# Key weights as float32 behind the first rows, their cast on VectorE, and ScalarE's first work in another order

## The edit

The key weights come no longer from GpSimd's queue as bf16 after the third slab, but from SyncE's as float32 in two halves behind rows 1, into space that later rows use; VectorE casts each half. SyncE's first loads stand in another order (constants for the decay mask behind the second slab, rotation tables behind the key weights). TensorE multiplies the first pair's keys in two halves of the contraction, with the second pair's transposes between them. ScalarE takes its first functions, casts, squares and affines in another order. Blocks 7 and 11 are scaled on VectorE. GpSimd issues the query weights two pairs earlier and the value weights one pair earlier.

```diff
--- before
+++ after
@@ -23,6 +23,14 @@
 
 PAIR = [(16 + 2 * p, 17 + 2 * p) for p in range(8)] + [(0, 1)] + [(2 * p, 2 * p + 1) for p in range(7, -1, -1)]
 CTX, OWN = 8, 9
+
+
+def scaled_by(s):
+
+    on_dve = (7, 11)
+    if s in on_dve:
+        return "xs_d", on_dve.index(s) + 1
+    return "xs", s + 1 - sum(t < s for t in on_dve)
 
 
 def is_ctx(idx):
@@ -121,7 +129,7 @@
 
 SEMAPHORES = (
 
-    "consts dpn adaf0 adaf1 adaf2 adaf3 wk wq wv wzb wgb wb gate_w wo_w fnw_row gate_row out_a out_b "
+    "consts dpn adaf0 adaf1 adaf2 adaf3 wk0 wk1 wq wv wzb wgb wb gate_w wo_w fnw_row gate_row out_a out_b "
     "xc0 xc1 xc2 xc3 xc4 xc5 xc6 xc7 rope0 rope1 rope2 rope3 rope4 rope5 "
     "slab0 slab1 slab2 slab3 xn0 xn1 xn2 xn3 xn4 xn5 "
 
@@ -130,7 +138,7 @@
 
     "tab_a cast_a sq xs aff_a ksum gtmp ck_sb cv_sb F0 v_sb stf kT_sb qdT_a Fst norm rt_sb sz sig h_sb hh cv0 sza sg esq "
 
-    "tab_d cast_d mod aff_d okey_cs okey_r xmTh gT R0 key_cs key_r R q_cs q_r Fadd PT bn bna var8 mean8 b1 mix_b "
+    "tab_d cast_d mod aff_d okey_cs okey_r xmTh gT R0 wk_d xs_d key_cs key_r R q_cs q_r Fadd PT bn bna var8 mean8 b1 mix_b "
     "cgh_z cgh cgh_h c1 conv t1 scR gate wo_s td res y "
 
     "ms rs kfo gT0 kfc stb kfb qfb Fmul rstd nmr A mix e_part e_ms e_rs"
@@ -275,6 +283,7 @@
         wgb = at(WGB, [128, 8, 1024], BF16)
         wv = at(WB, [128, 8, 1024], BF16)
         wk = at(WGB, [128, 8, 512], BF16)
+        wkf = [at(VB + 16384 + i * 8192, [128, 2048], F32) for i in range(2)]
         xs4 = [at(WGB + 8192 + i * 2048, [128, 1024], BF16) for i in range(4)]
         xc = [at((SZ if i < 4 else WZB - 16384) + i * 4096, [128, 1024], F32) for i in range(8)]
         xso = [at(VB + i * 2048, [128, 1024], BF16) for i in range(16)]
@@ -376,7 +385,8 @@
                     b = tok_banks(idx)[half]
                     empty(b)
                     if not half:
-                        e.wait_ge(S["xs"], 2 * idx + 2)
+                        for s in (2 * idx, 2 * idx + 1):
+                            e.wait_ge(S[scaled_by(s)[0]], scaled_by(s)[1])
                     for k4 in range(4):
                         for c in range(2):
                             k = half * 4 + k4
@@ -406,15 +416,32 @@
                         if c == 15:
                             ins.then_inc(S["g_mm"], 1)
 
+
             tok_t(0)
-            e.wait_ge(S["wk"], 16)
-            for p in range(8):
+            empty(2, 3)
+            modulated(0)
+            e.wait_ge(S["wk_d"], 1)
+            for c in range(2):
+                for k in range(4):
+                    e.matmul(pf(2 + c), lhsT=lhs(0, c, k), rhs=wk[:, k, :], start=(k == 0), stop=False)
+            tok_t(1)
+            e.wait_ge(S["wk_d"], 2)
+            for c in range(2):
+                for k in range(4, 8):
+                    ins = e.matmul(pf(2 + c), lhsT=lhs(0, c, k), rhs=wk[:, k, :], start=False, stop=(k == 7))
+                ins.then_inc(S["okey"], 1)
+                held[2 + c] = (("okey_cs", c + 1),)
+            modulated(1)
+            okey(2, 2)
+            okey(3, 3)
+            tok_t(2)
+            g_acc(0)
+            for p in range(2, 8):
                 modulated(p)
                 okey(2 * p, 2)
                 tok_t(p + 1)
                 okey(2 * p + 1, 3)
-                if p:
-                    g_acc(p - 1)
+                g_acc(p - 1)
             def ksum_acc(c):
                 return e.matmul(pf(2), lhsT=onesb, rhs=kfo[c], start=(c == 0), stop=(c == 15))
 
@@ -758,15 +785,11 @@
 
         def act(e):
 
-            e.wait_ge(S["consts"], 64)
+            e.wait_ge(S["tab_d"], 2)
+            e.activation(out=scT, in_=vT[:, :, 0:2], func=AF.Silu).then_inc(S["tab_a"], 1)
             e.activation(out=tmp16, in_=dlb, func=AF.Exp, scale=-1.0).then_inc(S["tab_a"], 1)
-            e.wait_ge(S["tab_a"], 1)
+            e.wait_ge(S["tab_a"], 2)
             e.activation(out=nlg, in_=tmp16, func=AF.Ln, bias=1.0).then_inc(S["tab_a"], 1)
-            e.wait_ge(S["tab_d"], 4)
-            for t in (kdec, qdec, kdecc[0], kdecc[1], dch, d2048):
-                e.activation(out=t, in_=t, func=AF.Exp, scale=-1.0)
-            e.activation(out=kdeco, in_=kdeco, func=AF.Exp, scale=-1.0).then_inc(S["tab_a"], 1)
-            e.activation(out=scT, in_=vT[:, :, 0:2], func=AF.Silu).then_inc(S["tab_a"], 1)
 
             def cast(i):
                 e.wait_ge(S[f"adaf{i}"], 16)
@@ -775,6 +798,8 @@
                 e.activation(out=adas[i].rearrange("p k c -> p (k c)")[:, 2048:4096], in_=adaf[i][:, 2048:4096], func=AF.Copy).then_inc(S["cast_a"], 1)
 
             def squares(idx):
+                if idx == 4:
+                    e.wait_ge(S["wk_d"], 2)
                 for s in (2 * idx, 2 * idx + 1):
                     i = XC_SLOT[s]
                     e.wait_ge(S[f"xc{i}"], XC_LANDED[s])
@@ -783,6 +808,8 @@
             def scaled(idx):
                 for s in (2 * idx, 2 * idx + 1):
                     i = XC_SLOT[s]
+                    if scaled_by(s)[0] == "xs_d":
+                        continue
                     e.wait_ge(S["rs"], s + 1)
                     e.activation(out=xs(s), in_=xc[i], func=AF.Copy, scale=rsb[i]).then_inc(S["xs"], 1)
 
@@ -801,17 +828,24 @@
                 ins.then_inc(S["aff_a"], 1)
 
             cast(0)
+            e.wait_ge(S["tab_d"], 4)
+            for t in (kdec, qdec, kdecc[0], kdecc[1], dch, d2048):
+                e.activation(out=t, in_=t, func=AF.Exp, scale=-1.0)
+            e.activation(out=kdeco, in_=kdeco, func=AF.Exp, scale=-1.0).then_inc(S["tab_a"], 1)
             cast(1)
+            cast(2)
             e.wait_ge(S["tab_d"], 8)
             e.activation(out=marg, in_=marg, func=AF.Exp).then_inc(S["tab_a"], 1)
-            cast(2)
             squares(0)
             scaled(0)
             cast(3)
+            squares(1)
             affine(0)
-            squares(1)
             scaled(1)
-            for p in range(8):
+            affine(1)
+            squares(2)
+            scaled(2)
+            for p in range(1, 8):
                 squares(p + 2)
                 affine(p + 1)
                 scaled(p + 2)
@@ -1052,7 +1086,15 @@
             e.tensor_copy(out=vT[:, :, 0:11], in_=pf(6)[:, 0:128].rearrange("p (a b) -> p a b", a=8)[:, :, 0:11]).then_inc(S["tab_d"], 1)
             e.memset(neghalf, -0.5)
             e.memset(onesb, 1.0).then_inc(S["tab_d"], 1)
-            e.wait_ge(S["tab_a"], 2)
+
+            def cast(i):
+                e.wait_ge(S[f"adaf{i}"], 16)
+                if i >= 2:
+                    e.wait_ge(S["mod_mm"], i - 1)
+                e.tensor_copy(out=adas[i].rearrange("p k c -> p (k c)")[:, 0:2048], in_=adaf[i][:, 0:2048]).then_inc(S["cast_d"], 1)
+
+            cast(0)
+            e.wait_ge(S["tab_a"], 3)
             f, b = nlg[:, 0:8], nlg[:, 8:16]
             for dst, src, col in ((kdec[:, 0:8], f, 1), (kdec[:, 8:16], b, 0), (qdec[:, 0:8], f, 2), (qdec[:, 8:16], b, 3),
                                   (kdecc[0][:, 0:8], f, 4), (kdecc[0][:, 8:16], b, 0), (kdecc[1][:, 0:8], f, 1), (kdecc[1][:, 8:16], b, 5)):
@@ -1061,16 +1103,8 @@
                 e.tensor_scalar(out=kdeco[:, c, :], in0=b, scalar1=pidx[:, 6 + c:7 + c], scalar2=None, op0=ALU.mult)
             e.tensor_scalar(out=d2048, in0=b, scalar1=2048.0, scalar2=None, op0=ALU.mult)
             e.tensor_scalar(out=dch, in0=nlg, scalar1=128.0, scalar2=None, op0=ALU.mult).then_inc(S["tab_d"], 1)
-            e.wait_ge(S["tab_a"], 3)
+            e.wait_ge(S["tab_a"], 4)
             e.tensor_scalar(out=qdec, in0=qdec, scalar1=0.125, scalar2=None, op0=ALU.mult).then_inc(S["tab_d"], 1)
-
-            def cast(i):
-                e.wait_ge(S[f"adaf{i}"], 16)
-                if i >= 2:
-                    e.wait_ge(S["mod_mm"], i - 1)
-                e.tensor_copy(out=adas[i].rearrange("p k c -> p (k c)")[:, 0:2048], in_=adaf[i][:, 0:2048]).then_inc(S["cast_d"], 1)
-
-            cast(0)
             cast(1)
 
             e.wait_ge(S["dpn"], 16)
@@ -1136,11 +1170,25 @@
                 e.wait_ge(S["okey_cs"], c + 1)
                 e.tensor_tensor(out=k_rb[c % 2], in0=kc, in1=ks, op=ALU.add).then_inc(S["okey_r"], 1)
 
+            def scaled(idx):
+                s = 2 * idx + 1
+                if scaled_by(s)[0] == "xs_d":
+                    e.wait_ge(S["rs"], s + 1)
+                    e.tensor_scalar(out=xs(s), in0=xc[XC_SLOT[s]], scalar1=rsb[XC_SLOT[s]], scalar2=None, op0=ALU.mult).then_inc(S["xs_d"], 1)
+
             affine(0)
+            for part in range(2):
+                e.wait_ge(S[f"wk{part}"], 16)
+                e.tensor_copy(out=wk[:, 4 * part:4 * part + 4, :].rearrange("p k c -> p (k c)"), in_=wkf[part]).then_inc(S["wk_d"], 1)
+            affine(1)
             for p in range(8):
                 okey(2 * p)
-                affine(p + 1)
+                if p:
+                    affine(p + 1)
+                    scaled(p + 2)
                 okey(2 * p + 1)
```

(25 more changed lines are left out.)

## What the kernel has to compute

```python
def reference(x, c, ctx, c_ctx, norm_w, ada_w, ada_b, w_in, ...):
    mod_x = jax.nn.silu(c) @ ada_w[0] + ada_b[0]        # (B, 3D): shift, scale, gate
    sh_x, sc_x, g_x = jnp.split(mod_x[:, None, :], 3, axis=-1)
    xm = rmsnorm(x, norm_w[0]) * (1.0 + sc_x) + sh_x
    cm = rmsnorm(ctx, norm_w[0]) * (1.0 + sc_c) + sh_c  # the same with c_ctx
    parts_x, (qx, kx, vx) = split_heads(xm @ w_in[0], rotary=True)
    parts_c, (qc, kc, vc) = split_heads(cm @ w_in[0], rotary=False)
    s_f, s_b = ctx_final_states(kc, vc, lg[0], lg[1])
    ret_x = bidir_retention(qx, kx, vx, lg[0], lg[1], s_f, s_b)
    y_x = merge_branches(parts_x, ret_x, ...)
    return rmsnorm(x + g_x * y_x, final_norm_w)
```

## Baseline

| what | value |
|---|---|
| time, median of 3 runs | 874.11 us |
| the profiled execution: its time, its span on the slowest core | 873.43 us, 871.4 us |
| spans of the 8 cores | 869.9 to 871.4 us |
| busy share: TensorE, VectorE, ScalarE, GpSimd | 93%, 52%, 45%, 39% |
| chain that ended last: TensorE, DMA | 87%, 6% |
| key weights, median from issue to landing | 16.7 us |

### Profiler output for the unedited kernel

How to read it: one execution, slowest core, us unless ns; L and a number is a source line. 1 busy time by engine, 2 the same in 40 slices (tenths; PEclk the granted TensorE clock), 3 DMA queues, 4 the chain that set the end, 5 groups by cost and what they waited for, 6 DMA issues and landing times.

```text
span 871.4 us, 14972 instructions; the slowest of 8 cores (869.9 to 871.4 us)
## 1 busy us (share of the span) xinstructions
PE 809.0 (93%) x4784; PEld 404.8 (46%) x4872; DVE 452.5 (52%) x1082; ACT 391.0 (45%) x682; POOL 341.5 (39%) x364
## 2 busy tenths in 40 slices
PE   0079999999998999999999999999999999999996
PEld 0045445555554554545444444444444444444443
DVE  2457525787777867758533442344255412333436
ACT  3589746898567555546542122122212221222222
POOL 0136524665667846657310302211153143232333
PEclk9999999999999999999999999999999999999999
DMA  8988952230092000001210755326007170034143
GB/s 255 288 277 181 217 118 92 74 109 11 10 158 55 5 8 5 7 1 25 50 26 10 134 99 90 55 50 98 1 12 134 39 155 1 24 117 149 52 143 144
DMA packets 23425, 75.80 MB, mean 87 GB/s; under 512 B 2859, under 2 KB 9131, under 8 KB 21686
## 3 DMA queue, kind: packets, MB, share of 16 engines
q0 software_dynamic: 5328, 27.27, 19.6%
q1 hardware_dynamic: 18022, 47.59, 17.3%
HBM read 93.72 MB, written 8.39 MB: 117 GB/s over the span
## 4 chain that ended last, share of the span: by engine, by line
PE 87%; DMA 6%; issue 2%; ACT 1%; DVE 1%; POOL 1%; SPq 1%; DVEq 0%; POOLq 0%; ACTq 0%
PE P L350 65%; PE P L719 6%; PE P L742 6%; DMA wt<-ada_w 4%; DMA cm<-rope 2%; PE P L383 2%; PE P L436 2%; PE P L405 2%; PE P L498 1%; PE P L609 1%; PE P L522 1%; PE P L600 1%; PE P L601 1%; PE P L586 0%; PE P L419 0%
## 5 line engine op out<-in xcount | busy, mean ns | idle before, releaser
L350 PE MATMUL P<-xmt,vb 128*128 128x512 bf16 x1252 | 281.1, 379 | 1.5
L350 PEld LDWEIGHTS P<-xmt,vb 128*128 128x128 bf16 x1280 | 124.7, 98 | 149.4
L350 PE MATMUL P<-wt,xmt 128*128 128x512 bf16 x665 | 155.3, 382 | 5.0 <-ACT xmt L799 3.8
L350 PE MATMUL P<-xmt,wt 128*128 128x512 bf16 x490 | 116.0, 379 | 4.5 <-DVE tm L1125 3.4
L1559 POOL TENSOR_TENSOR kz<-tm,wt 128x1024 bf16<-128x1024 f32 x16 | 45.7, 2857 | 160.1 <-DVE wt L1367 160.1
L350 PEld LDWEIGHTS P<-wt,xmt 128*128 128x128 bf16 x688 | 65.7, 98 | 76.6 <-issue 6.2
L350 PEld LDWEIGHTS P<-xmt,wt 128*128 128x128 bf16 x512 | 49.0, 98 | 58.6 <-issue 3.6
L1330 DVE TENSOR_TENSOR wt<-P,wt 128x512 f32<-128x512 f32 x32 | 22.1, 692 | 83.5 <-ACT wt L979 83.5
L979 ACT ACTIVATE wt<-P 128x512 f32<-128x512 f32 x32 | 19.1, 597 | 94.7 <-PE P L350 94.7
L350 PE MATMUL P<-vb,wt 128*128 128x512 bf16 x256 | 59.8, 379 | 0.0
L719 PE MATMUL P<-kz,vb 128*128 128x512 bf16 x250 | 59.5, 379 | 0.3
(11 more groups left out here) (186 smaller groups left out, 1198.2 us busy)
## 6 DMA issues: line engine op xcount, KB each, us to landing
kz<-x SPq DMA_DIRECT2D x24, 512.0 KB, 8.3
wt<-x SPq DMA_DIRECT2D x24, 512.0 KB, 5.2
vb<-w_conv POOLq DMA_DIRECT2D x16, 512.0 KB, 10.1
out<-wt SPq DMA_DIRECT2D x15, 512.0 KB, 3.0
st<-ada_w SPq DMA_DIRECT2D x2, 2048.0 KB, 13.7
wt<-ada_w SPq DMA_DIRECT2D x2, 2048.0 KB, 28.5
vb<-w_mix POOLq DMA_DIRECT2D x8, 512.0 KB, 11.6
cm<-rope SPq DMA_DIRECT2D x33, 64.0 KB, 4.5
```

The source lines that it names most:

```text
L350: ins = e.matmul(pf(b)[:, 0:wid], lhsT=lhs_(k), rhs=rhs_(k), start=(k == 0), stop=(k == 7))
```

## Measured

The kernel needs nearly the same time, 0.32% less.

| | before | with the change |
|---|---|---|
| time, median | 873.95 us | 871.30 us |
| ratio, with 95% interval | | 0.9968 (0.9960 to 0.9976) |
| profiled execution: its time, span of the slowest core | 873.43 us, 871.4 us | 870.91 us, 869.2 us |
| spans of the 8 cores | 869.9 to 871.4 us | 866.4 to 869.2 us |

A forecast was written before the change was run, and what follows sets the result against it. The prediction took the fourth slab's landing to bound the first 70 us, TensorE from about 57 us on. The third pair's 5.7 us, less half a microsecond for new waits, gave 874.1 - 5.2 = 868.9 us, range 866.8 to 871.6.

The forecast's parts named there:

- The slab, 6 us earlier: First 70 us: with the key weights' transfer off its path, the fourth slab lands at about 35.5 us instead of 41.7.
- From the slab to the third pair, paced by rows 2: Rows 2 land near 48.5 us; ScalarE's work then puts the third pair's key product at about 58, 5.7 us earlier.
- VectorE's two scalings keep the gain and add none: In the pairs: scalings take 1.1 us each off ScalarE, whose pair is as long as TensorE's 6.07 us; no added gain.
- TensorE then carries the gain to the end: After the third pair's key product, TensorE sets the pace and carries the 5.7 us gain to the end.
- The half microsecond left off for new waits: Half a microsecond taken off the 5.7 us gain for new waits, leaving 5.2 us.
- The way to the other side, rows starved behind the key weights and beside GpSimd's earlier weights: Rows 2 and later land after 56 us, TensorE starves pair by pair, about 876 us; chance of slower 0.05.

## Looking back

### Why the forecast had the direction right and the size too large

The measured 871.30 us lies 0.3 us inside the upper end of the forecast's range (866.8 to 871.6 us): the range covered what the sum, 868.9 us, had too large. The main cause of the 2.65 us gained (873.95 to 871.30 us, ratio 0.9968) is that the key weights no longer share the DMA engines with the fourth slab of modulation weights. Without that part the rest of the change made the kernel slower, 875.75 us (ratio 1.0023); that part alone made it faster, 872.48 us (0.9984). So it is needed, but about half of the gain comes only together with the new orders: alone, it brought the slab 4.0 us forward, and the first key product, which then needs both halves of the weights, started no earlier than before, so that 1.4 us reached the third pair of rows. In the whole change 3.5 us did. Of the 2.1 us between the two, the first two rotation tables behind the slab give 0.9 (with them put back ahead of it the third pair started at 60.68 us instead of 59.76). The rest is left to the other new orders, above all the product split in halves, the transposes of rows 1 between them and ScalarE's squares of rows 1 moved into its wait for the modulation; which of these gives it is not shown, since they were not run apart.

- *The slab, 6 us earlier.* It was 4.46 us, mean of the cores (its product started at 39.11 instead of 43.57 us). This term was too large, and it is the step that failed first: nearly all of the key weights' 6.6 us of DMA time was put before the slab's landing, but with their move alone the slab gained 4.0. The two rotation tables that also moved behind it, which the forecast left out, gave 1.07 us with the rest in place; together the two came to less than their sum. The bound could be estimated before the change. GpSimd issues the key weights when the third slab has landed; its timeline in the kernel before, core 0, has

```profile
27.20 0.76 POOL L1423 DMA_DIRECT2D wt<-w_k  x1 [26.52 <-DMA wt<-ada_w]
```

  and the fourth slab landed at 41.7, 14.5 us later. Behind the third slab came 3.28 MB on SyncE's queue (1.05 of rows 0, 0.13 of tables, 2.10 of the slab), by that queue's 3.17 us per MB (17.3% of 871.4 us for 47.59 MB) an estimated 10.4 us. By this estimate only some 4 us were anyone else's. With the change, on core 6, the third slab's cast began at 27.7 us as the slab landed and the fourth slab landed at 37.6, 9.9 us later; by the same rate its 3.15 MB (no tables) are 10.0. The Trainium skill, "DMA: Bandwidth & Descriptors", section "Queues, rings and completion order", says that a DMA engine takes turns between its queues packet by packet. The trace agrees that the queues shared: the key weights took 16.7 us to land for 6.6 us of transfer; in what proportion, no run here shows by itself.
- *From the slab to the third pair, paced by rows 2.* The third pair's key product was forecast 5.7 us earlier, counted from the landing of rows 2 behind the key weights. It was 3.54 us earlier (59.76 instead of 63.30). With half of the key weights left out, rows landed a median of 3 to 5 us sooner behind their issue and it started at 59.79 us, so the bytes ahead of rows 2 were not what held it. The order of instructions did: TensorE's eight first key products (3.0 us on core 6) and transposes of rows 1, then ScalarE's affine of rows 1 and only then, at 52.28 us on core 6, its squares of rows 2, which had landed at 50.65. The forecast had the landing at 48.5, too early by as much as the slab on that core (37.6 against 35.5 us), and the squares start with it. Beside this path stands TensorE's own, the key products of the first two pairs. With the transposes put first, ScalarE's squares of rows 2 came 1.0 us earlier, but the first key product 3.6 us later, and the third pair started 0.94 us later. From the slab's product to the third pair it took 19.7 us before and 20.7 after.
- *VectorE's two scalings keep the gain and add none.* They cost 0.7 us in the trace; the times alone do not decide it (870.57 us without them, its interval overlapping). With both blocks back on ScalarE the rest of the pairs took 41.86 us from the third pair's key product on (six cores of eight) instead of 42.57. The forecast counted what they take off ScalarE and not what they put on VectorE, where block 7's scaling took 2.25 us and its rotation and affine stood behind it.
- *TensorE then carries the gain to the end.* Right: 2.59 us at the first product behind the pairs, 2.65 us in the time. The half microsecond left off for new waits was 0.95 (from the third pair's key product to the first product behind the pairs 42.57 against 41.62 us), 0.7 of it the scalings'.
- *The way to the other side, rows starved behind the key weights and beside GpSimd's earlier weights.* It did not come in the profiled execution of the whole change, where the stretch from the third pair to behind the pairs took 42.5 to 42.6 us on every core. With the scalings on ScalarE a wait of this kind, for tables and not for rows, showed on two cores, where 64 KB tables took 21.8 and 20.3 us and the stretch 48.31 and 43.95 us.

What stays open: in which proportion the two queues shared the engines, and what the split product, the transposes, ScalarE's order and GpSimd's earlier query and value weights each give or cost, since they were not run apart.

### What to carry to other kernels

The gain of taking a transfer out of another's way is bounded by the time between two landings less the time of the bytes that the late one has ahead of it anyway; read that off before counting the whole transfer as won. Then follow each engine's program order behind the landing: a wait in front of an in-order engine (here one on weights ahead of transposes that don't need them) takes the gain back. An order made for early data can cost with late data: with the key weights on their old queue the rest of the change brought the third pair 1.1 us later, while with them moved it brought it 2.1 us earlier than the move alone. Work moved to another engine is to be costed there, beside what that engine's successors wait for.

### What the runs showed of the hardware that was not expected

VectorE's scaling of a 128x1024 float32 block took 2.25 and 1.63 us. VectorE's timeline with the change, core 6:

```profile
60.19 2.25 DVE L1177 TENSOR_SCALAR vb<-wt,cm 128x1024 bf16<-128x1024 f32 x1 [0.90 <-POOL cm L1482]
...
73.22 1.63 DVE L1177 TENSOR_SCALAR vb<-kz,cm 128x1024 bf16<-128x1024 f32 x1
```

and GpSimd's on the same core:

```profile
60.05 0.76 POOL L1471 DMA_DIRECT2D wt<-w_q  x1
60.83 1.06 POOL L1486 TENSOR_TENSOR kz<-tm 128x512 bf16<-128x512 bf16 x1
...
73.23 1.05 POOL L1486 TENSOR_TENSOR kz<-tm 128x512 bf16<-128x512 bf16 x1
```

Both scalings end some 0.55 us after GpSimd's operation does (62.44 after 61.89, 74.85 after 74.28), as if they had stood still while it ran. In the 0.64 us before that, the first of them stood beside GpSimd's issuing of the query weights (60.05 to 60.81). VectorE's cast of a key weights' half, twice as many elements, took 1.23 us at 43.73, with no GpSimd instruction beside it. The Trainium skill, "SBUF — State Buffer", section "Who interferes with whom", says that VectorE in its modes with two ports and GpSimd lock each other out for a whole instruction. The rows fit such a lockout, with VectorE the one that waited; in which mode the scaling ran, no run here shows, and a scaling without GpSimd beside it was not run.

A transfer of 64 KB took 21.8 us from issue to landing on one core and 20.3 on another, with casting transfers on the other queue, in the execution with the scalings back on ScalarE; the first core's span was 872.3 us, the others' 866.7 to 868.7. With the key weights' move alone one core had such a transfer of 18.6 us. What held them, no run here shows.
